# A transformer-like layer on eight cores: its prelude in another order, and the last eight slots of its main loop folded into the others

**Trace summary.** One profiled execution on the slowest core, in us unless ns is written; L12 is line 12 of the kernel. 1 busy time (PEld: TensorE's weight loads), 2 busy tenths in 40 slices (PEclk: granted clock), 3 DMA queues, 4 the chain that ended last, 5 costly groups with the idle time before them and its releaser, 6 DMA issues.

```text
span 3119.1 us, 44021 instructions; the slowest of 8 cores (3082.5 to 3119.1 us)
## 1 busy us (share of the span) xinstructions
PE 2698.9 (87%) x14643; PEld 1306.1 (42%) x14899; DVE 1724.5 (55%) x2561; ACT 754.0 (24%) x1377; POOL 656.7 (21%) x569
## 2 busy tenths in 40 slices
PE   1516979988766899999999999999689999999996
PEld 1316534444332444444444444444234444444442
DVE  6865345777758666424454544546424454545547
ACT  1237323433335444330001000012220001000013
POOL 3725312365533222100000000000410000000004
PEclk9998989999878899999999999999889999999998
DMA  9986788877673533544444444445753444444435
GB/s 226 210 207 179 143 166 174 177 160 163 132 203 67 170 129 122 149 72 78 82 70 80 80 70 81 77 72 95 201 148 71 81 77 73 82 74 75 81 68 189
DMA packets 135112, 378.48 MB, mean 121 GB/s; under 512 B 20768, under 2 KB 60512, under 8 KB 122992
## 3 DMA queue, kind: packets, MB, share of 16 engines
q0 software_dynamic: 54640, 207.63, 38.8%
q1 hardware_dynamic: 80256, 168.02, 16.7%
HBM read 508.18 MB, written 75.04 MB: 187 GB/s over the span
## 4 chain that ended last, share of the span: by engine, by line
PE 70%; DVE 10%; DMA 9%; issue 4%; POOL 4%; ACT 2%; SPq 1%; DVEq 0%; ACTq 0%; POOLq 0%
PE PS L1769 27%; PE PS L1794 25%; PE PS L1716 3%; PE PS L1049 3%; PE PS L1060 3%; DMA SB<-w_ada 2%; PE PS L1068 2%; PE PS L584 2%; DMA ys<-SB 1%; POOL SB L1681 1%; POOL SB L1698 1%; DMA SB<-ub 1%; DMA xpos<-SB 1%; DMA SB<-ys 1%; DVE SB L2005 1%
## 5 line engine op out<-in xcount | busy, mean ns | idle before, releaser
L1769 PE MATMUL PS<-SB 128*128 128x512 bf16 x4014 | 884.6, 379 | 5.4 <-ACT SB L1917 1.1
L1794 PE MATMUL PS<-SB 128*128 128x512 bf16 x3762 | 839.2, 382 | 43.1 <-ACT SB L1889 37.3
L2005 DVE TENSOR_TENSOR SB<-PS,SB 128x512 f32<-128x512 f32 x928 | 636.1, 691 | 149.7 <-DVE SB L2005 114.2
L1991 DVE TENSOR_TENSOR SB<-SB 128x512 bf16<-128x512 f32 x256 | 187.1, 732 | 789.6 <-ACT SB L1917 789.6
L1769 PEld LDWEIGHTS PS<-SB 128*128 128x128 bf16 x4096 | 400.7, 98 | 484.1 <-issue 1.5
L1794 PEld LDWEIGHTS PS<-SB 128*128 128x128 bf16 x3840 | 377.0, 98 | 500.6 <-issue 53.5
L1917 ACT ACTIVATE SB<-PS 128x512 f32<-128x512 f32 x256 | 152.5, 597 | 1462.1 <-PE PS L1769 1462.1
L1590 POOL DMA_DIRECT2D SB<-w_ff x128 | 91.5, 715 | 1596.0 <-PE PS L1769 793.5
L1716 PE MATMUL PS<-SB 128*128 128x512 bf16 x1001 | 224.2, 382 | 9.7 <-ACT SB L1492 7.4
L444 PE MATMUL PS<-SB 128*128 128x2 bf16 x1536 | 53.4, 164 | 128.1 <-DMA SB<-w_ada 128.1
L1716 PEld LDWEIGHTS PS<-SB 128*128 128x128 bf16 x1024 | 100.9, 99 | 128.9 <-issue 13.4
(11 more groups left out here) (197 smaller groups left out, 2477.1 us busy)
## 6 DMA issues: line engine op xcount, KB each, us to landing
SB<-w_ff POOLq DMA_DIRECT2D x128, 1024.0 KB, 8.4
SB<-w_ada POOLq DMA_DIRECT2D x96, 512.0 KB, 10.9
SB<-xp SPq DMA_DIRECT2D x16, 1024.0 KB, 6.3
ys<-SB SPq DMA_DIRECT2D x16, 1024.0 KB, 6.1
yp<-SB SPq DMA_DIRECT2D x15, 1024.0 KB, 4.5
SB<-rec SPq DMA_DIRECT2D x32, 386.0 KB, 5.9
rec<-SB SPq DMA_DIRECT2D x16, 516.0 KB, 3.9
SB<-xs SPq DMA_DIRECT2D x8, 1024.0 KB, 38.6
```

Of the source, the lines that this page charges most:

```text
L1769: mm = e.matmul(PS[(G * 8 + i) % 4][:, :], lhsT=wv[:, k, (cc % 2) * 128:(cc % 2 + 1) * 128], rhs=HTU[u][k][:, th * 512:(th + 1) * 512], st ...
L1794: mm = e.matmul(PS[4 + n % 4][:, :], lhsT=AT[G % 2][:, cc, t * 128:(t + 1) * 128], rhs=wv[:, cc, (nb % 2) * 512:(nb % 2 + 1) * 512], start ...
L1991: done.inc(e.tensor_tensor(out=AT[G % 2][:, cc, th * 512:(th + 1) * 512], in0=R, in1=R, op=ALU.mult), ("sq", G, i))
L2005: done.inc(e.tensor_tensor(out=fsl, in0=PS[bank][:, :], in1=fsl, op=ALU.add), ("f", G, n))
```

**Old kernel.**

- time, median of 3 (lowest to highest): 3128.75 us (3123.34 to 3135.53)
- the profiled execution's own time: 3120.74 us
- its span, slowest core (all cores): 3119.1 us (3082.5 to 3119.1)
- busy share of PE, DVE, ACT, POOL: 87%, 55%, 24%, 21%
- GB/s moved, first five slices of 78 us: 226, 210, 207, 179, 143
- granted TensorE clock, mean of the core: 0.961
- chain that ended last, by engine: PE 70%, DVE 10%, DMA 9%, issue 4%, POOL 4%

**Task.**

```python
mod = silu(c) @ w_ada + b_ada                       # 2048 -> 6*2048
x = x_sample + grid_pos_embed(...)                  # latent tokens only
h = rmsnorm(x, g_pre_mix) * (1 + scale_m) + shift_m
u_a, v_a, u_b = split(h @ w_in, [1024, 2048], axis=-1)
y_a = u_a * (einsum(w_s, rmsnorm(v_a)) + b_s)       # chunks of 128 positions
# S5, 64 groups of 16 channels, 64 complex states per group and direction
lam_bar = exp(lam * dt);  b_bar = ((lam_bar - 1) / lam)[..., None] * b
h_f, h_b = scan(u_b, lam_bar, b_bar, h0_f), scan(..., reverse=True)
y = real(c_f @ h_f + c_b @ h_b) + d * u_b
y_b = gelu(y) * sigmoid(gelu(y) @ w_glu + b_glu)
x = x + gate_m * rmsnorm(concat(rmsnorm(y_a), rmsnorm(y_b)) @ w_out)
f = square(relu(h2 @ w_ff1)) @ w_ff2;  x = x + gate_f * rmsnorm(f)
```

**Change tried.** It has these parts:

- The two halves of each B and C stack are both made by VectorE, six operations for each direction of a group where it had three; GpSimd makes none, and issues the 32 pieces of w_ada without work in between.
- The store of x with its positions comes behind all eight stores of the B records on the SP queue, and the loads of the second half of x stand between stores of tables.
- TensorE takes more of the modulation ahead of the B flips; the turns 0 and 1 run beside the tables (two sets of diagonals instead of one); turns 2 and 3 are cut in halves around the strips, and strips 4 to 7 lie in slots 0 to 3 (before: 5 to 7 in slots 0 to 2).
- The main loop has 64 slots. Slots 8 to 31 carry 32 scan steps (four in three slots), slots 32 to 63 one each. u_b is made in slots 0, 6, 12, 18, 24, 32, 40, 48 (and three behind each).
- The loads of the GLU's input and weights come behind the loop, the former in another order among the last stores. DMAs issued by GpSimd that carry PACKET are cut at 4096 instead of 8192.

```diff
-    SLOTS = 64 + LAG
+    SLOTS = 64
+    def steps(t):
+        if t < LAG:
+            return []
+        return list(range((t - LAG) * 4 // 3, (t - LAG + 1) * 4 // 3)) if t < 32 else [t]
+    UB_AT = (0, 6, 12, 18, 24, 32, 40, 48)
...
-    PACKET = 8192
+    PACKET = 4096
...
+    DIAG += [words(A_GEN_END + i * 128, 128) for i in range(4)]
... # sp_start
         for gt in range(8):
-            e.wait_ge(dv.sem, dv["pos", gt])
-            C("st_xpos", 16).inc(e.dma_start(out=xpos_d[gt * 128:(gt + 1) * 128, :], in_=XS[gt]), gt)
             e.wait_ge(ac.sem, ac["bt", gt, 1])
...
+        for gt in range(8):
+            e.wait_ge(dv.sem, dv["pos", gt])
+            xp.inc(e.dma_start(out=xpos_d[gt * 128:(gt + 1) * 128, :], in_=XS[gt]), gt)
...
+        for c in range(8):
+            tables(c)
+        e.wait_ge(xp.sem, xp[7])
         e.wait_ge(pe_.sem, pe_["T", 0])
         for i in range(8, 12):
             xload(e, i)
+        for c in range(8, 12):
+            tables(c)
+        e.wait_ge(pe_.sem, pe_["T", 1])
+        for i in range(12, 16):
+            xload(e, i)
+        for c in range(12, 16):
+            tables(c)
... # pe_start
-        mods(0, 3)
+        mods(0, 6)
+        rows(0)
+        mods(6, 7)
         for gt in range(8):
-            rows(gt)
-            mods(3 + 3 * gt, 6 + 3 * gt)
             flip_b(gt)
-        mods(27, 32)
-        turn(0)
-        turn(1)
+            mods(7 + 3 * gt, 8 + 3 * gt)
+            if gt < 7:
+                rows(gt + 1)
+            mods(8 + 3 * gt, 10 + 3 * gt)
+        mods(31, 32)
+        turn(0, 0, 16)
+        turn(1, 0, 16)
         strips(0)
+        turn(2, 0, 8)
         strips(1)
-        turn(2)
+        turn(2, 8, 16)
         strips(2)
+        turn(3, 0, 8)
         strips(3)
-        turn(3)
-        strips(4)
+        turn(3, 8, 16)
... # dve_start, B stacks; the C stacks in the same way
-                t1, t2 = (x[:, 0:512].rearrange("p (g n h) -> p g n h", g=4, n=8) for x in TV)
-                done.inc(e.tensor_tensor(out=t1, in0=pr, in1=br, op=ALU.mult))
-                step(e.tensor_tensor(out=t2, in0=pi, in1=bi, op=ALU.mult))
+                t = [x[:, 0:512].rearrange("p (g n h) -> p g n h", g=4, n=8) for x in TV + TP]
+                for x, a, b in zip(t, (pr, pi, pr, pi), (br, bi, bi, br)):
+                    done.inc(e.tensor_tensor(out=x, in0=a, in1=b, op=ALU.mult))
+                e.wait_ge(done.sem, done.n)
...
-                step(e.tensor_tensor(out=BSB[gt % 2][:, :, d, 0, :].rearrange("p g (n h) -> p g n h", n=8), in0=t1, in1=t2,
-                                     op=ALU.subtract), ("bs", gt))
+                for r, op in ((0, ALU.subtract), (1, ALU.add)):
+                    done.inc(e.tensor_tensor(out=BSB[gt % 2][:, :, d, r, :].rearrange("p g (n h) -> p g n h", n=8), in0=t[2 * r],
+                                             in1=t[2 * r + 1], op=op), ("bs", gt))
... # sp_main; pool_main's load of w_glu moves behind the loop too
-            if t in (67, 71):
-                e.wait_ge(pe_.sem, pe_["U", 31])
...
-                for u, q in ((0, 0), (0, 1)) if t == 67 else ((0, 2), (1, 0), (1, 1), (1, 2)):
-                    yg_load(e, u, q)
+        e.wait_ge(pe_.sem, pe_["U", 31])
+        for k in range(2):
+            sy = C("st_y2_%d" % k, 16)
+            e.wait_ge(sy.sem, sy[24 + k])
+        for u, q in ((0, 0), (0, 1), (0, 2)):
+            yg_load(e, u, q)
         for P in (30, 31):
             store_y(P)
+        for q in range(3):
+            yg_load(e, 1, q)
... # pe_main
         for t in range(SLOTS):
-            s = t - LAG
...
-            if s >= 0:
+            for s in steps(t):
                 states(s)
                 if s % 2 == 0 and s >= 4:
                     out((s - 4) // 2)
-            if t < 64:
-                mod(t)
-            if t < 3:
-                strips(5 + t)
+            mod(t)
+            if t < 4:
+                strips(4 + t)
```

More of the change, by code:

```diff
@@ L207, in build @@
     LAG = 8
-    SLOTS = 64 + LAG
-    def ub_of(t):
-        gt, i = divmod(t - LAG + 8, 8)
-        return (gt, i) if 0 <= gt < 8 and i < 4 else None
-    PACKET = 8192
+    SLOTS = 64
[4 more added lines that the diff above has]
+    UB_AT = (0, 6, 12, 18, 24, 32, 40, 48)
+    def ub_of(t):
+        for gt, t0 in enumerate(UB_AT):
+            if t0 <= t < t0 + 4:
+                return gt, t - t0
+        return None
+    PACKET = 4096
     def flat(tile):
@@ L359, in sp_start @@
             xload(e, i)
-        dv, ac, pe_, po = C("s_dve"), C("s_act"), C("s_pe"), C("s_pool")
+        dv, ac, pe_ = C("s_dve"), C("s_act"), C("s_pe")
         for gt in range(8):
-            e.wait_ge(dv.sem, dv["pos", gt])
-            C("st_xpos", 16).inc(e.dma_start(out=xpos_d[gt * 128:(gt + 1) * 128, :], in_=XS[gt]), gt)
             e.wait_ge(ac.sem, ac["bt", gt, 1])
@@ L368, in sp_start, with tables @@
         xp = C("st_xpos", 16)
-        e.wait_ge(xp.sem, xp[7])
-        for c in range(16):
+        for gt in range(8):
+            e.wait_ge(dv.sem, dv["pos", gt])
+            xp.inc(e.dma_start(out=xpos_d[gt * 128:(gt + 1) * 128, :], in_=XS[gt]), gt)
+        def tables(c):
             e.wait_ge(ac.sem, ac["cos", c])
@@ L376, in sp_start @@
             xload(e, i)
+        for c in range(8, 12):
[5 more added lines that the diff above has]
+            tables(c)
         for gt in range(8):
             e.wait_ge(dv.sem, dv["cs", gt])
-            e.wait_ge(po.sem, po["cs", gt])
             e.wait_ge(ac.sem, ac["cs", gt])
@@ L382, in sp_start @@
                                                         in_=CSB[gt % 2].rearrange("p g d w m -> p g (d w m)")), gt)
[L383 to L386, removed]
             if gt >= 1:
@@ L398, in gen_done @@
     def gen_done(e):
-        for name, last in (("s_pe", ("k", 7)), ("s_act", ("cs", 7)), ("s_dve", ("strip", 7)), ("s_pool", ("cs", 7)), ("gen_sp", "gen")):
+        for name, last in (("s_pe", ("k", 7)), ("s_act", ("cs", 7)), ("s_dve", ("strip", 7)), ("gen_sp", "gen")):
             c = C(name)
@@ L448, in pool_start @@
     def pool_start(e):
[L449 to L473, removed]
+        done, ac, pe_ = C("s_pool"), C("s_act"), C("s_pe")
+        for i in range(32):
             piece(e, i)
@@ L482, in pool_start @@
                 piece(e, i)
[L483 to L500, removed]
+        e.wait_ge(pe_.sem, pe_["T", 2])
+        C("ld_wv0", 16).inc(e.dma_start(out=flat(WV[0]), in_=w_in_v[0], max_dma_last_dim=PACKET), "wv")
+        pool_pieces(e, 0, LAG)
     def pool_pieces(e, t0, t1):
@@ L532, in pe_start @@
     def pe_start(e):
-        done, ac, dv, po, ld, lg = C("s_pe"), C("s_act"), C("s_dve"), C("s_pool"), C("ld_c", 16), C("ld_g", 16)
+        done, ac, dv, ld = C("s_pe"), C("s_act"), C("s_dve"), C("ld_c", 16)
         def rows(n):
@@ L544, in flip_b @@
             e.wait_ge(dv.sem, dv["bs", gt])
-            e.wait_ge(po.sem, po["bs", gt])
             for b in range(2):
@@ L568, in strips, with turn @@
             done.inc(mm, ("k", gt))
-        def turn(q):
-            for k in range(16):
+        def turn(q, k0, k1):
+            for k in range(k0, k1):
                 b = (6, 7, 0, 1)[k % 4]
@@ L584, in turn @@
                     mm = e.matmul(PS[b][:, t * 128:(t + 1) * 128], lhsT=XS[(q % 2) * 4 + t][:, k * 128:(k + 1) * 128],
-                                  rhs=DIAG[t], start=True, stop=True)
+                                  rhs=DIAG[(q % 2) * 4 + t], start=True, stop=True)
                 done.inc(mm, ("t", q, k))
-            done.at["T", q] = done.n
+            if k1 == 16:
+                done.at["T", q] = done.n
         e.wait_ge(ac.sem, ac["sct"])
+        e.wait_ge(ld.sem, ld["small"])
         e.matmul(PS[0][:, 0:64].rearrange("p (k v) -> p k v", v=2), lhsT=IDF, rhs=BADA[:, 0:32].unsqueeze(2).to_broadcast([128, 32, 2]),
@@ L640, in act_start, with table @@
                          ("bt", gt, b))
-        for c in range(16):
+        def table(c):
             e.wait_ge(dv.sem, dv["tturn", c])
@@ L653, in act_start @@
         start_root(e, 0)
-        turned(e, 0, range(16))
-        act_cs(e, 0)
         start_root(e, 1)
+        for c in range(4):
+            table(c)
+        e.wait_ge(dv.sem, dv["scm"])
+        for n in range(4):
+            turned(e, 0, range(4 * n, 4 * n + 4))
+            table(4 + n)
         for n in range(4):
             turned(e, 1, range(4 * n, 4 * n + 4))
[L659 to L662, removed]
+            table(8 + n)
+        for n in range(4):
+            table(12 + n)
+            squares(e, 8 + n)
+        act_cs(e, 0)
         start_root(e, 2)
-        act_cs(e, 2)
         for n in range(4):
@@ L667, in act_start @@
             squares(e, 12 + n)
+            if n == 1:
+                act_cs(e, 1)
+        act_cs(e, 2)
+        start_root(e, 3)
+        turned(e, 3, range(8))
         act_cs(e, 3)
-        start_root(e, 3)
-        turned(e, 3, range(16))
```

(116 more changed lines are left out.)

**Predicted.** It took DMA queues and a serial VectorE, ScalarE, TensorE chain to bound the prelude, PE slots 8 to 31, VectorE the last eight slots. Sum: 3129 - 37 - 20 + 8 - 12 = 3068 us, range 3033 to 3110.

**Outcome.** Change in run time: -1.0%.

The changed kernel takes 3094.28 us (median; 3088.75 to 3095.94), a ratio to the kernel before of 0.9895 with a 95% interval of 0.9881 to 0.9909: about 33 us faster, where 61 were forecast. The time lies inside the range.

What follows compares the result with a forecast made beforehand.

Steps and rivals of the forecast that it cites:

- Doubling VectorE's products is free: Prelude stacks: six VectorE operations at 0.69 us, 4.2 us in all, cost no more than three at about 4.5 us.
- the feared way to a slower kernel: Prelude: products stay at 1.5 us, 96 extra operations add 144 us, giving about 3249 us; chance of slower 0.07.
- The prelude gains 37 us: Before slot 0: 65 MB at about 230 GB/s take some 280 us, so slot 0 at about 290 us, 35 to 40 earlier.
- The later store of x takes its 27 us wait off the chain: Prelude: storing x later removes the 27 us wait for that store from the chain; part of the prelude's 37 us.
- the turns beside tables: Prelude: turns run beside tables fill stretches where the queues stand at 0.63; part of the prelude's 37 us.
- The fold costs 23 us inside the loop: Slots 8 to 31: the moved scan steps cost about 15 us of PE's own work, plus 8 us for crowding.
- The term for the queues: Slots 8 to 31: a third more records and stores push the DMA share from 0.83 to nearly full, costing 8 us.
- The passage gains 47 us: Loop end to GLU: the eight last slots' 35 us go, and about 12 us of waiting for the last record load.

**Why the prediction had the side right, and the gain nearly twice too large.**

The main cause of the measured 33 us is two gains and one price. The new prelude brings the first slot from 332.2 to 313.1 us (medians of the cores). The fold of the last eight slots shortens the way from the last U to the GLU from 78.6 to 50.2 us. The loop pays 20.2 of that: 14.3 us in slots 8 to 31 and 5.9 in the slots of U. Run apart, the new prelude with the old loop had a ratio of 0.9934 (0.9904 to 0.9963) to the kernel before, some 20 us, and the fold of the loop on top of it gave 6 us up to the GLU by the medians of the stages.

**Doubling VectorE's products is free: right.** They took 1.51 us beside GpSimd and 0.69 without its halves, so that the feared way to a slower kernel, products of 1.5 us whatever GpSimd does and 144 us more, is out. With the stacks alone moved to VectorE the kernel before had its first slot 5.8 us earlier, and a ratio of 0.9979 (0.9967 to 0.9991). The Trainium skill, SBUF — State Buffer, section "Who interferes with whom", says that a VectorE instruction with two SBUF inputs contends with a GpSimd instruction that reads SBUF. The trace agrees, with 1507 ns for these products beside GpSimd's and 685 without them.

**The prelude gains 37 us: half of it came, and this term was mis-sized.** The forecast took 65 MB at 230 GB/s, so slot 0 at 290 us. Before and after (each from 0 to the first slot; the columns end with PE clock, DMA share, GB/s), first the kernel before:

```profile
0.00:332.00 332.00, 137.33 (x1442) 109.99 (x1444) 223.07 (x283) 137.28 (x200) 151.02 (x157) 0.96 0.84 200
```

and the kernel after:

```profile
0.00:314.00 314.00, 141.04 (x1394) 113.91 (x1395) 202.03 (x357) 134.72 (x201) 40.29 (x73) 0.89 0.92 209
```

The rate was 209 GB/s, not 230. On these two cores the DMA engines' own time, share times span, is 279 us before and 289 after, so that idle time fell from 53 to 25 us while the transfers cost 10 more (5 more by the medians of the cores, 277 and 281 us); 290 us would have needed queues that hardly ever stand idle. A rate like 230 GB/s was seen in the first 78 us of the kernel before (226, with a share of 0.93); the whole prelude didn't hold it. Three of the eight cores came nearer to the forecast, with slot 0 at 297 to 300 us and 219 to 221 GB/s; why these three isn't shown. The Trainium skill, DMA: Bandwidth & Descriptors, section "Issuing engines are not separate DMA queues", says that transfers started by different engines run on the same 16 DMA engines and interleave. The trace agrees: from 150 to 200 us of the kernel before, GpSimd's queue (software_dynamic) and SP's (hardware_dynamic) filled the engines together (packets, MB, share):

```profile
q0 software_dynamic: 1159, 4.18, 54.2%
q1 hardware_dynamic: 3537, 6.97, 46.1%
```

**The later store of x takes its 27 us wait off the chain: the wait left, its bytes did not.** SP issues the eight stores of x right ahead of the first stores of tables, and the chain of the changed kernel now waits 30.6 us, from 165.25 us on, for one of these. In the 31 us from 165 to 196 us the SP queue held 98.8% of the engines' time and moved 10.12 MB:

```profile
q1 hardware_dynamic: 2161, 10.12, 98.8%
```

Two more waits for stores of tables follow on the same core, of 18.6 and 20.4 us, so that the three make 70 of the last 149 us before slot 0.

**What in the prelude gave the gain.** The forecast named the store of x and the turns beside tables. Putting the turns back behind the tables, with the loads of x's second half, moved slot 0 from 313.1 to 321.4 us (8.3), putting the store of x back moved it to 316.9 (3.8), and the stacks alone had given 5.8. That these add up to 17.9 of the 19.1 us is in part chance: an execution with the very same prelude (only the load of w_glu, after the loop, moved) had its slot 0 at 308.1 us, 5 us from 313.1. Clear of that are the turns, and less surely the stacks, whose ratio is below 1 by its interval too; what the place of the store is worth stays open. The 27 us wait that stood on the chain was no measure of it, since with that store back in its old place the last B flip came 21 us later on one core and slot 0 (by the medians) only 3.8.

**The fold costs 23 us inside the loop (15 for TensorE, 8 for crowded queues): 20.2 measured, in part by luck.** The term for the queues had the wrong cause, and a term was missing. Slots 8 to 31 carry a third more steps and took 173.7 us instead of 159.4. That is TensorE's own work there, as forecast, but not of the steps alone: these slots hold 136 matmuls more (1369 for 1233), 104 of them of the eight steps and 32 of two groups of u_b that the new plan brings there from later slots. At 0.22 us each (16 of them took 3.61 us), those 32 are about 7 of the 14.3 us, and the forecast didn't name them. The crowding that it expected in the same slots (DMA share 0.84 before, 0.91 after, medians) cost nothing that shows there, as TensorE's busy time grew by as much as the slots (158.6 to 172.9 us, medians). The rest stands in the slots of U, 259.8 instead of 253.9 us, though they hold 12 matmul groups of u_b and no longer 16, and TensorE is busy there for 222 us instead of 230. On all eight cores TensorE's first matmuls of the chunk mixer wait 7.4 us for VectorE there, where they waited 0.5 us at most before: with the extra steps VectorE is behind when slot 32 begins, and runs its scans of these steps to the end before it makes the mixer's weights. The 16 matmuls of u_b right behind that wait take 5.97 us instead of 3.61; the granted clock was 0.68 of full (2.4 GHz) from 569.6 to 591 us there, and 1.00 from 561.8 to 575 us before. First the kernel before, then after (timelines of one core each):

```profile
565.89 0.38 PE L1076 MATMUL PS<-SB 128*128 128x128 bf16 x4 [0.45 <-DVE SB L1295]
568.71 3.61 PE L1049 MATMUL PS<-SB 128*128 128x512 bf16 x16
```

```profile
580.63 0.59 PE L1082 MATMUL PS<-SB 128*128 128x128 bf16 x4 [7.38 <-DVE SB L1301]
584.95 5.97 PE L1055 MATMUL PS<-SB 128*128 128x512 bf16 x16
```

So what shows beside TensorE's own work is a wait for VectorE, and not one for crowded queues; no run took it away to measure what it comes to. About 4 of the 5.9 us there go with the shorter packets, as the kernel with the long ones took 256.1; in what way isn't shown.

**The passage gains 47 us (35 for the eight slots, 12 for the last record load): 28.4 came, and this is the other failed step.** It counted one stretch mostly twice. The chain before showed a wait of 11.79 us from 860.74 us on for a record load (the last but one). VectorE's last scan in that kernel:

```profile
874.19 1.26 DVE L1284 TENSOR_TENSOR_SCAN SB<-SB 128x528 f32<-128x528 f32 x1 [0.17 <-DVE SB L1279]
```

VectorE was still scanning when that load landed at 872.5 us, and the last output, gelu and stores had to follow its last scan, so most of the 12 us was not to be had beside the eight slots. What could be had is SP's time for four of the last eight stores, which the load held up: half of the 10.6 us in which SP issued them, an estimate, not tried. The last scan ended 50.3 us behind the last U before and 14.3 after (medians): 36 us, close to the 35 of the forecast, though in part by luck. The forecast read its 35 us from 818 to 853 us, and that stretch begins 9 us ahead of the last U on its core and ends 22 us ahead of the end of the last scan (875.5 us). Then 7 to 8 us were given back. From the last scan to TensorE's start in the next stage it took 10.5 us before (60.8 less 50.3) and 17.6 after (31.9 less 14.3). VectorE's last scan in the kernel after:

```profile
841.96 2.07 DVE L1290 TENSOR_TENSOR_SCAN SB<-SB 128x528 f32<-128x528 f32 x1 [0.17 <-DVE SB L1285]
```

and the SP queue of the same core:

```profile
835.19 1.46 SPq L1343 DMA_DIRECT2D SB<-ymix  x3
846.42 13.68 SPq L954 DMA_DIRECT2D ymix<-SB  x8
...
862.27 1.78 SPq L1343 DMA_DIRECT2D SB<-ymix  x1
```

The eight last stores of y take 13.7 us to issue behind three loads of 1 MB, and the three loads behind them end at 864.1 us; GpSimd, whose load of w_glu leaves at 845.0 us, ends its stage at 864.9, last of all engines. With that load 3.4 us earlier the passage took 48.8 us instead of 50.2, and the SP queue was still only about 1 us ahead of GpSimd. Both would have to end earlier; that wasn't tried.

**The packets.** The prediction gave them no price, and they have none in the sum: with 8192 put back the ratio was 0.9909 (0.9884 to 0.9935) against 0.9895 (0.9881 to 0.9909), which doesn't tell them apart. Only with 4096 did some cores reach slot 0 before 301 us (three of eight in each of two executions with the new prelude, none of eight in each of two with 8192); that the packets are the cause isn't shown.

**What to carry to other kernels.**

Before adding the gains of two waits that stand behind each other at the end of a chain, look whether another engine is still at work over the second: VectorE's last scan at 874.2 us left little worth to the load that was waited for from 860.7 to 872.5 us. Size a stage that fills the DMA queues by share times span of the whole stage (279 us here), with the idle time that is to stay added, and not by bytes over the rate of its best stretch. A transfer that is moved behind others on the same queue still stands in front of what follows it: the 27 us wait for the store of x became one of 31 us for the table store behind it. Work that is folded into slots filled by TensorE pays its full time there: of the 36 us by which the last scan came earlier, 20 us went into longer slots and 8 us were lost at the end of the stage.

**What the runs showed that I had not expected.**

- A DMA issue on the SP queue took about 0.6 us in the loop (four stores in 2.5 us), but 1.7 us behind three loads of 1 MB and beside GpSimd's load of 2 MB (eight stores in 13.7 us).
- GpSimd's end of stage was reached only 19.8 us after it had issued the 2 MB load of w_glu (845.0 to 864.9 us), about the 19.2 us which that load took to land, although its last arithmetic ended at 847.4 us. With that load issued at 831.8 us, in the kernel with it moved, the end came at 852.3 us, 20.5 us later, and the load took 19.9.
- Packets of half the length (105,328 instead of 54,640 on GpSimd's queue for the same 207.63 MB) raised that queue's share from 38.6% (the changed kernel with 8192 put back) to 41.4% and left the time unchanged within the intervals.
- In the changed prelude TensorE's granted clock is lower (0.89 against 0.96 over the prelude; from 200 to 250 us a mean of 0.74, between the two levels of 1.2 and 2.4 GHz, against 1.00, all at 2.4 GHz), at about the same busy time of 141 and 137 us. TensorE does its fp32 turns there in pieces from 170 us on, with waits for ScalarE between them.
